# A decoder layer with a mixture of experts: two buffers of split weights, an earlier load, and router products of un-normalised sums

**Trace summary.** How to read it: one execution, slowest core, us unless ns; L and a number is a source line. 1 busy time by engine, 2 the same in 40 slices (tenths; PEclk the granted TensorE clock), 3 DMA queues, 4 the chain that set the end, 5 groups by cost and what they waited for, 6 DMA issues and landing times.

```text
span 1133.3 us, 20233 instructions
## 1 busy us (share of the span) xinstructions
PE 960.3 (85%) x8120; PEld 501.7 (44%) x8121; DVE 403.7 (36%) x995; ACT 273.2 (24%) x427; POOL 20.3 (2%) x50
## 2 busy tenths in 40 slices
PE   8999999997689979666959959696996999969974
PEld 8898999742235524111414314141441444423431
DVE  6877777742123322111313212121331333212324
ACT  6645364411112211011212211121221222111211
POOL 4000000100000000000000000000000000000000
PEclk9999999998889989878989989898998999989988
DMA  9762358999998999999999999999999999999996
GB/s 357 273 242 94 131 230 364 377 436 426 436 430 345 437 427 430 435 429 430 436 429 431 433 430 431 435 429 431 435 429 431 435 429 431 434 430 430 436 419 259
DMA packets 22546, 442.48 MB, mean 390 GB/s; under 512 B 2800, under 2 KB 4336, under 8 KB 6640
## 3 DMA queue, kind: packets, MB, share of 16 engines
q1 hardware_dynamic: 22368, 441.72, 92.0%
q10 hardware_dynamic: 144, 0.26, 0.1%
HBM read 440.34 MB, written 1.05 MB: 389 GB/s over the span
## 4 chain that ended last, share of the span: by engine, by line
DMA 67%; PE 28%; DVE 3%; ACT 1%; issue 1%; SPq 1%; DVEq 0%; ACTq 0%
DMA ring<-in_w_gu 50%; DMA ring<-in_w_dn 17%; PE bank L992 6%; PE bank L640 4%; PE bank L641 4%; PE bank L642 4%; PE bank L1034 4%; DMA ring<-in_w_in 1%; PE bank L907 1%; PE bank L892 1%; DVE split L1273 0%; PE bank L713 0%; DVE ring L1340 0%; PE bank L865 0%; PE bank L690 0%
## 5 line engine op out<-in xcount | busy, mean ns | idle before, releaser
L992 PE MATMUL bank<-ring,arena 128*32 128x512 f32 x3136 | 406.9, 656 | 124.7 <-DMA ring<-in_w_gu 124.7
L992 PEld LDWEIGHTS bank<-ring,arena 128*32 128x32 f32 x3136 | 139.1, 119 | 359.9 <-issue 186.5
L1034 PE MATMUL bank<-ring,arena 128*32 128x512 f32 x1568 | 182.1, 594 | 29.5 <-DMA ring<-in_w_dn 29.5
L1639 DVE TENSOR_SCALAR arena<-bank 128x256 f32<-128x256 f32 x49 | 20.8, 425 | 436.1 <-PE bank L992 436.1
L1240 ACT ACTIVATE arena<-arena 128x256 f32<-128x256 f32 x49 | 20.5, 418 | 454.0 <-DVE arena L1639 454.0
L1034 PEld LDWEIGHTS bank<-ring,arena 128*32 128x32 f32 x1568 | 65.7, 109 | 109.2 <-issue 81.5
L640 PE MATMUL bank<-split 128*128 128x256 f32 (+1 forms) x352 | 109.1, 310 | 4.0 <-DVE split L1286 1.4
L641 PE MATMUL bank<-split 128*128 128x256 f32 (+1 forms) x352 | 107.1, 304 | 0.0
L642 PE MATMUL bank<-split 128*128 128x256 f32 (+1 forms) x352 | 107.0, 304 | 0.0
L1246 ACT ACTIVATE arena_split<-bank,arena 128x512 fp32r<-128x512 f32 x49 | 33.7, 688 | 202.5 <-PE bank L1034 202.5
L1273 DVE TENSOR_TENSOR split<-ring,split 128x1024 fp32r<-128x1024 f32 x57 | 69.9, 1226 | 18.8 <-ACT split L1074 18.7
(11 more groups left out here) (283 smaller groups left out, 762.3 us busy)
## 6 DMA issues: line engine op xcount, KB each, us to landing
ring<-in_w_gu SPq DMA_DIRECT2D x61, 4096.0 KB, 28.9
ring<-in_w_dn SPq DMA_DIRECT2D x29, 4096.0 KB, 21.9
ring<-in_w_in SPq DMA_DIRECT2D x10, 2048.0 KB, 9.1
ring<-in_w_dn SPq DMA_DIRECT2D x8, 1024.0 KB, 16.5
ring<-in_w_gu SPq DMA_DIRECT2D x5, 1024.0 KB, 23.9
ring<-in_w_branch SPq DMA_DIRECT2D x2, 2048.0 KB, 8.4
ring<-in_w_dn SPq DMA_DIRECT2D x2, 2048.0 KB, 8.9
ring<-in_w_gu SPq DMA_DIRECT2D x2, 2048.0 KB, 8.8
```

The costliest lines, as they stand in the source:

```text
L992: last = pe.matmul(bank[0][SLOTS * q:SLOTS * (q + 1), :], xgT[:, c % 2, c // 2, :], piece(PIECES_E * step + k)[:, o:o + 512], start=(c == ...
L1034: last = pe.matmul(bank[2][r:r + SLOTS, :], actT[:, f % 2, SLOTS * (f // 2):SLOTS * (f // 2 + 1)], piece(PIECES_E * step + GU_PIECES)[:, f ...
```

**Old kernel.**

- median of 3 runs: 1135.04 us (1134.83 to 1136.75)
- the profiled execution: 1135.03 us, its span 1133.3 us
- TensorE matmul busy: 85% of the span, granted clock 0.937
- VectorE, ScalarE, GpSimd busy: 36%, 24%, 2%
- read from HBM: 440.34 MB, 389 GB/s over the span
- chain that ended last: DMA 67%, TensorE 28%, VectorE 3%, ScalarE 1%

**Reference program.**

```python
h = layer_norm(DN_ALPHA * h + mix, ln1_g[l], ln1_b[l])   # mix = hybrid_mixer(...) @ w_o
# moe_ffn:
logits = (xt @ w_router + b_router).astype(jnp.float32)   # 32 experts
top_v, top_e = lax.top_k(logits, TOP_K)                   # top 4
gate = jax.nn.softmax(top_v, axis=-1)
gu = xb @ w_gu[e] + b_gu[e]                               # 1024 x 2048 per expert
return act @ w_dn[e] + b_dn[e]                            # 1024 x 1024 per expert
```

**Change tried.** SPLITS becomes 2. The first MB of expert 1's second piece, whose memory the third buffer had covered, is loaded as soon as the piece whose semaphore it shares has landed, instead of after the mix's end; the 4 MB of expert 1's first piece still come at the mix's end. The router's products are made of the sums in front of the norm: with the sum z, its mean m and 1/std r, the logits are r (z W) - r m (column sums of W) + constant. So TensorE transposes z as soon as VectorE has made it, multiplies with the router's weights as the stationary operand (eight chunks in four column groups, so that a 128x128 block of four partial sums comes out), ScalarE copies that block, and one more matmul with fold, a matrix of four stacked 32x32 identities, adds the four up and turns them. VectorE multiplies by r and adds the rest. GpSimd makes fold and two rows of column sums. ScalarE normalises all four quarters of h after it has taken the partial sums, and the gather waits for it. The names of new semaphores are left out here.

```diff
@@ -69,7 +69,7 @@
...
 
-SPLITS = 3
+SPLITS = 2
 TAIL = ["Y0", "Y1", "Y2", "O0", "Y3", "O1", "Y4", "O2", "Y5", "O3", "Y6", "Y7", "O4", "O5", "O6", "O7"]
@@ -292,7 +292,9 @@
...
         gpg = take(TT * 64).rearrange("p (a r) -> p a r", a=TT)
-        gpgT = take(T).rearrange("p (a t) -> p a t", a=TT)[0:64]
+        gpgT_words = take(T)
+        gpgT = gpgT_words.rearrange("p (a t) -> p a t", a=TT)[0:64]
+        lgT = gpgT_words.rearrange("p (a t) -> p a t", a=TT)
         iota_e = take(E)
@@ -307,11 +309,14 @@
...
         own = take(ITEMS)
+        wr_bs, fold = ownT[:, 0:2 * E], own[:, 0:E]
         local_words = take(TT * ITEMS)
...
         ones_f = local_words[:, 0:P]
-        wr_b = take(E)
-        igate = take(TT * ITEMS).rearrange("p (a i) -> p a i", a=TT)
+        igate_words = take(TT * ITEMS)
+        igate = igate_words.rearrange("p (a i) -> p a i", a=TT)
+        lg_const, lg_sum = igate_words[:, 0:E], igate_words[:, E:2 * E]
+        lg_add = igate_words[:, 2 * E:4 * E].rearrange("p (a e) -> p a e", a=TT)
         slot1 = take(TT * E).rearrange("p (a e) -> p a e", a=TT)
@@ -490,11 +495,12 @@
...
 
+            sp.wait_ge(piece_in[1], 16)
+            load_part(1, 1, 0, MID // 2, piece_in[1])
+
             sp.wait_ge(mix_ps, 2 * TT)
...
             load_part(1, 0, 0, PIECE_WORDS, piece_in[0])
-            sp.wait_ge(piece_in[1], 16)
-            load_part(1, 1, 0, MID // 2, piece_in[1])
 
@@ -600,17 +606,20 @@
...
             link(pool.tensor_tensor(wr_parts, wr[:, :, :], l1b.unsqueeze(2).to_broadcast([P, KC, E]), ALU.mult))
-            pool.tensor_tensor(wr[:, :, :], wr[:, :, :], l1g.unsqueeze(2).to_broadcast([P, KC, E]), ALU.mult)
+            pool.tensor_tensor(fold, ident[:, 0:E], ident[:, E:2 * E], ALU.add)
+            link(pool.tensor_tensor(wr[:, :, :], wr[:, :, :], l1g.unsqueeze(2).to_broadcast([P, KC, E]), ALU.mult))
             pool.memset(ones_f, 1.0)
-            for half in (4, 2):
-                link(pool.tensor_tensor(wr_parts[:, 0:half, :], wr_parts[:, 0:half, :], wr_parts[:, half:2 * half, :], ALU.add))
-            pool.tensor_tensor(wr_b, wr_parts[:, 0, :], wr_parts[:, 1, :], ALU.add).then_inc(wr_sb, 1)
+            for k, source_parts in enumerate((wr_parts, wr)):
+                link(pool.tensor_tensor(wr_parts[:, 0:4, :], source_parts[:, 0:4, :], source_parts[:, 4:8, :], ALU.add))
+                pool.tensor_tensor(fold, fold, ident[:, (2 + k) * E:(3 + k) * E], ALU.add)
+                link(pool.tensor_tensor(wr_parts[:, 0:2, :], wr_parts[:, 0:2, :], wr_parts[:, 2:4, :], ALU.add))
+                link(pool.tensor_tensor(wr_bs[:, k * E:(k + 1) * E], wr_parts[:, 0, :], wr_parts[:, 1, :], ALU.add))
+            pool.memset(nb_step[:, 0:1], -1.0).then_inc(wr_sb, 1)
             kw = dict(allow_small_or_imprecise_dtypes=True, channel_multiplier=0)
...
             pool.iota(iota_item, pattern=[[1, ITEMS]], base=0, **kw)
-            pool.memset(nb_step[:, 0:1], -1.0)
             pool.iota(nb_step[:, 1:], pattern=[[SLOTS, T // SLOTS - 1]], base=SLOTS, **kw)
@@ -846,27 +855,30 @@
...
                 for g in range(2):
-                    if tt == 1 and g == 0:
-                        pe.wait_ge(hat_dve, 1)
-                    else:
-                        pe.wait_ge(hat_act, 2 * tt + g + 1 - tt)
+                    pe.wait_ge(z_sum, 2 * tt + g + 1)
                     for c in range(4):
...
                     last.then_inc(hT_ps, 1)
-                pe.wait_ge(wr_sb, 1)
-                pe.matmul(bank[tt][:, 0:E], ones_f, wr_b, start=True, stop=False)
+                if tt == 0:
+                    pe.wait_ge(wr_sb, 1)
+                    pe.matmul(bank[1][:, 2 * P:2 * P + 2 * E], ones_f, wr_bs, start=True, stop=True).then_inc(const_ps, 1)
+
+            for tt in range(TT):
+                if tt == 1:
+                    pe.wait_ge(const_sb, 1)
                 for c in range(KC):
                     if c % 4 == 0:
-                        if tt == 1 and c == 0:
-                            keep_busy(8, 4)
                         pe.wait_ge(hT_a, 2 * tt + c // 4 + 1)
-
-                    last = pe.matmul(bank[tt][:, 0:E], hT[:, c, tt * P:(tt + 1) * P], wr[:, c, :],
-                                     start=False, stop=(c == KC - 1))
-                last.then_inc(lg_ps, 1)
-                if tt == 0:
-                    keep_busy(14, 4)
+                    g = c % 4
+                    last = pe.matmul(bank[tt][E * g:E * (g + 1), 0:P], wr[:, c, :], hT[:, c, tt * P:(tt + 1) * P],
+                                     start=(c < 4), stop=(c >= 4))
+                last.then_inc(part_ps, 1)
+                keep_busy(8, 4)
+
+            for tt in range(TT):
+                pe.wait_ge(part_sb, tt + 1)
+                pe.matmul(bank[tt][:, P:P + E], lgT[:, tt, :], fold, start=True, stop=True).then_inc(lg_ps, 1)
 
@@ -931,6 +943,7 @@
...
 
+            pe.wait_ge(hat_act, 2 * TT)
             pe.wait_ge(pick_sb, 1)
@@ -1205,18 +1218,22 @@
...
 
+            def take_partial(tt):
+                sc.wait_ge(part_ps, tt + 1)
+                sc.copy(lgT[:, tt, :], bank[tt][:, 0:P]).then_inc(part_sb, 1)
+
             first_std(0)
-            normalise(0, 0)
-            normalise(0, 1)
-
             for tt in range(TT):
...
                             bank[4 + 2 * tt + g][:, :].rearrange("p (c t) -> p c t", t=P)).then_inc(hT_a, 1)
-                if tt == 0:
-                    first_std(1)
-                    normalise(1, 1)
+            first_std(1)
+            take_partial(0)
+            take_partial(1)
+            for tt in range(TT):
+                for j in range(2):
+                    normalise(tt, j)
             for tt in range(TT):
@@ -1523,13 +1540,20 @@
...
                 hs = h[:, tt, j * 512:(j + 1) * 512]
-                link(v.scalar_tensor_tensor(out=hs, in0=hs, scalar=ALPHA, in1=bank[2 * tt + j][:, :],
-                                            op0=ALU.mult, op1=ALU.add))
+                v.scalar_tensor_tensor(out=hs, in0=hs, scalar=ALPHA, in1=bank[2 * tt + j][:, :],
+                                       op0=ALU.mult, op1=ALU.add).then_inc(z_sum, 1)
+                v.wait_ge(z_sum, 2 * tt + j + 1)
                 link(v.bn_stats(bn6[:, 12 * tt + 6 * j:12 * tt + 6 * j + 6], hs))
...
                 v.tensor_scalar(lrstd[:, tt:tt + 1], lstat[:, 2 * tt + 1:2 * tt + 2], LN_EPS, None, ALU.add).then_inc(var1, 1)
+                if tt == 1:
+                    v.wait_ge(br_in, 16)
+                    v.wait_ge(const_ps, 1)
+                    v.tensor_tensor(lg_const, bank[1][:, 2 * P:2 * P + E], br, ALU.add)
+                    v.tensor_copy(lg_sum, bank[1][:, 2 * P + E:2 * P + 2 * E]).then_inc(const_sb, 1)
+                    v.wait_ge(const_sb, 1)
                 v.wait_ge(std1, tt + 1)
@@ -1541,13 +1565,16 @@
...
             first_statistics(1)
-            v.tensor_scalar(h[:, 1, 0:512], h[:, 1, 0:512], lstat[:, 2:3], lrstd[:, 1:2], ALU.subtract, ALU.mult).then_inc(hat_dve, 1)
-
-            v.wait_ge(br_in, 16)
+            v.wait_ge(rstd1, TT)
+            for tt in range(TT):
+                link(v.scalar_tensor_tensor(out=lg_add[:, tt, :], in0=lg_sum, scalar=lshift[:, tt:tt + 1], in1=lg_const,
+                                            op0=ALU.mult, op1=ALU.add))
+
             v.wait_ge(iotas, 1)
...
                 v.wait_ge(lg_ps, tt + 1)
-                link(v.tensor_tensor(lg[:, tt, :], bank[tt][:, 0:E], br, ALU.add))
+                link(v.scalar_tensor_tensor(out=lg[:, tt, :], in0=bank[tt][:, P:P + E], scalar=lrstd[:, tt:tt + 1],
+                                            in1=lg_add[:, tt, :], op0=ALU.mult, op1=ALU.add))
                 link(v.max(top8[:, tt, :], lg[:, tt, :]))
```

More of the change, by code:

```diff
@@ L377, in build @@
         y_sb = sem("y_sb"); y_sum = sem("y_sum"); y_hi_sb = sem("y_hi_sb"); var1 = sem("var1"); std1 = sem("std1"); h1_sb = sem("h1_sb")
-        rstd1 = sem("rstd1"); hat_act = sem("hat_act"); hat_dve = sem("hat_dve"); wr_sb = sem("wr_sb")
+        rstd1 = sem("rstd1"); hat_act = sem("hat_act"); z_sum = sem("z_sum"); const_ps = sem("const_ps"); const_sb = sem("const_sb"); part_ps = sem("part_ps"); part_sb = sem("part_sb"); wr_sb = sem("wr_sb")
         hT_a = sem("hT_a"); lgmax = sem("lgmax"); gexp_sb = sem("gexp_sb")
```

**Forecast.** TensorE paces the part before the first expert (223.71 us), expert-weight transfers follow and shift one to one. Sum 9.0 + 0.7 + 1.3 + 0.2 = 11.2 us on 1135.03 gives 1146.2, range 1141.5 to 1150.5, chance 0.85.

**Outcome.** The edit cost 1.2% of the run time.

The changed kernel takes 1148.52 us (median, 1146.95 to 1150.70), the kernel before, on the same chip, 1135.57. The ratio is 1.0117, 95% interval 1.0105 to 1.0129: +13 us where +11.2 was forecast. The profiled execution took 1149.96 us with a span of 1148.2, 14.9 more than the span of before.

A forecast was written before the change was run, and what follows sets the result against it.

The forecast's parts named there:

- (a): Start: unit 2's subtraction falls behind block 0's slow conv taps, and units 3 and 4 wait too; +3.6 us.
- (b): Conv blocks, units 5 to 9: 4.22 + 3.2 = 7.42 against 5.76 us, in two rounds; +3.3 us.
- (c): Units 10 to 18: gate activations before unit 12's cast +1.6, VectorE's list +1.6, a dropped wait -1.4 us.
- (d): Units 40 to 42: the gates' sigmoids delay a cast and its subtraction; +0.7 us.
- (e): Last unit: with two buffers it starts later and ends at 210.4 instead of 209.1; +1.3 us.
- router, to the first expert: Both token halves arrive together, VectorE takes them in turn: second mask 219.8 against 218.32, +1.5, of which 1.3 counted elsewhere.
- from there to the end: Expert part: a later first expert shifts the whole weight stream one to one, experts at 29.1 us as before.
- a unit that starts from a stop takes 3.2: TensorE's units of split weights: from a stop 3.2 us, semaphore included, against a steady 2.88 us.
- if the taps of block 0 miss the selects, -2.2: Start: low end of the range, block 0's conv taps not running against GpSimd's selects; -2.2 us.
- The rival by which two buffers suffice: Front part: idle time of ScalarE and VectorE covers all stalls but the last unit's and router's; 1136.5 us, chance 0.05.
- The clock rival: Gap at unit 2 drops TensorE to 1.2 GHz for three units, +5 us: 1151 to 1152; chance 0.07.
- The early MB: Load issued before the mix's end, delaying the 4 MB behind it: worth 0, bounds -0.5 and +0.7 us.

The follow-up runs named there:

- e5: Changed kernel plus 18 filler matmuls on TensorE between the first and second mask's matmuls; 1148.41 us, ratio 1.0116 to the kernel before.
- e7: Changed kernel with GpSimd's constants (its selects) started only after VectorE finishes block 0's conv taps; 1149.32 us, ratio 1.0117 to the kernel before.
- e4: Changed kernel with the next unit's split put ahead of the block's own work in the eight conv steps; 1140.28 us, ratio 1.0042.
- e1: Kernel before with SPLITS = 2 and nothing else; 1150.11 us, ratio 1.0143.
- e2: Changed kernel with three buffers and the load order of before, leaving the new router alone; 1134.62 us, ratio 0.9995 to the kernel before.
- e3: Changed kernel with the early MB loaded behind the mix again, as before; 1149.48 us, ratio 1.0125 to the kernel before.
- e10: Changed kernel as it is, run again beside e11 on the same chip; 1148.99 us, ratio 1.0116 to the kernel before.
- e11: The kernel of e3 (changed kernel, load order of before) run again beside e10; 1149.88 us, ratio 1.0130 to the kernel before.
- e9: e5 plus five filler products in TensorE's wait before unit 2 and two more ahead of unit 0; 1147.45 us, ratio 1.0106.
- e8: Changed kernel with three buffers, load order of before, 18 fillers between the masks and the split first in conv blocks; 1134.68 us, ratio 0.9998.

**Why the prediction was right or wrong.**

The stalls and their places were right and the time lies in the range, but what the stalls do to TensorE's clock was missed, and the first expert starts at 238.50 where 235 was named. The loss is 12.95 us (1148.52 - 1135.57) for the 11.2 forecast, and 14.9 in the profiled execution. By the steps of the forecast, changed kernel against before, each mark's gain minus the one ahead of it:

| step | forecast | profiled run | e5 (clock 1.00 at both places) |
|---|---|---|---|
| (a) up to unit 5 | +3.6 | +5.05 | +3.14 |
| (b) units 6 to 9 | +3.3 | +3.53 | +3.52 |
| (c) units 10 to 18 | +2.1 | +2.03 | +2.02 |
| (d) units 19 to 43 | +0.7 | +0.81 | +0.72 |
| (e) up to the mix's end | +1.3 | +1.49 | +1.48 |
| router, to the first expert | +0.2 | +1.88 | +0.42 |
| from there to the end | 0 | +0.1 | +0.5 |

(For (c) the 2.1 is what its taken sum of 9.0 leaves after (a) and (b). e5 has the code of the changed kernel up to the masks; that its clock held at unit 2 is the luck of that execution.)

- **(a)** Its two parts were as written: the subtraction done at 18.4, TensorE started at 18.46. The term is mis-sized by what follows: "a unit that starts from a stop takes 3.2" held in e5 (18.00 to 21.21) and not in the changed kernel, where unit 2 took 4.7 (18.41 to 23.10) with a granted clock of 0.50 from 20 to 22 us. Its low end, "if the taps miss the selects, -2.2", was wrong: in e7 they miss them, and later taps meet them.
- **(b)** 4.22 + 3.2 against 5.76 was the right sum; e4 shows that it is the work ahead of the split that breaks the cover. The rival by which two buffers suffice is out: e1 has only that edit and is 1.4% slower. The Trainium skill's page Trainium Kernel Development and Optimization (Best Practices) advises to double-buffer so that transfers overlap with compute; here engines fill the buffers, not transfers, and with two of them the kernel is slower (1150.11 us in e1). Two buffers come within 0.5 us of sufficing up to unit 9 if the refill is first in the lists (e4).
- **(c) to (e)** came out within 0.2 us each. In the last unit TensorE restarts at 217.62 and VectorE's chain takes the same 5.98 us (218.70 to the end of the last sum at 224.68).
- **Router.** This is the step that missed most. The forecast laid the two top-4 chains one behind the other and priced that at VectorE: the second mask is done 13.35 us later than before (231.67 against 218.32), with 12.91 at the mix's end, so +0.44 for the +0.2 forecast. What it did not look at was TensorE in the meantime: a wait of 1.72 us between the masks, where the longest wait of the kernel before was 0.40. All seven kernels profiled with the new router and no filler there (changed, e2, e3, e4, e7, e10, e11) show a granted clock near 0.50 behind it; the four with the filler and the two with the old router show 1.00. Up to the first expert it costs 1.5 us with two buffers and 0.65 with three, where it lasts half as long (219.3 to 222.7 us in e2, 231.1 to 237.9 in the changed kernel).
- **The clock rival** was right in kind and wrong in size and place. It was priced at one stretch of three units at unit 2, +5; its own sum, 3 x 2.88 half hidden, gives 4.3. The runs show +1.5 to 1.9 at unit 2 and +1.5 in front of the first expert in the profile. TensorE's timeline in unit 2 of the changed kernel, at either clock:

```profile
18.80 0.28 PE L651 MATMUL bank<-split 128*128 128x256 f32 x1
18.92 0.28 PE L649 MATMUL bank<-split 128*128 128x256 f32 x1
...
20.15 0.41 PE L651 MATMUL bank<-split 128*128 128x256 f32 x1
20.37 0.41 PE L649 MATMUL bank<-split 128*128 128x256 f32 x1
```

  One starts every 0.12 us or every 0.21 (19.94 to 22.50 for twelve), so that a whole unit of 24 would take about 5.1 us at the low clock by these rows, not the 5.76 of the forecast, and here the low clock covers part of one. The Trainium skill (TensorE: Matmul & The Clock Gate, HAM oscillation) has it that gaps between bursts bring the low clock back; it tells of waits for transfers. The trace agrees at both places, but not at each wait: behind e5's of 2.99 us at unit 2 and behind those of 1.42 to 1.53 us in the conv blocks the clock stayed at 1.00. At the masks the filler shows the wait to be the cause; at unit 2 no run shows it (e9 missed its aim). Both places together take the forecast's 11.2 to 14.6, near the 14.9 of the profiled execution; other runs of the same kernel are up to 3 us shorter.
- **The expert part** shifts one to one within 2 us: 909.0 to 911.0 us from the first expert on, the longest where the low clock reaches into it. **The early MB** at 0 is not refuted at the load, but the medians with the late load are 0.9 and 1.0 us higher, outside the forecast's +0.7.

The step that failed: the forecast's sum treated TensorE's rate behind each new wait as the steady one, at no cost. The runs show 1.5 us for it in front of the first expert, and 1.5 us at unit 2 where the clock fell there.

**What to carry to other kernels.**

A buffer can be taken away where the refill's latency fits under what is left, as in units 5 to 9 of e4. Ask what stands ahead of the refill in each engine's list, and put the refill first before counting buffers (8 of 13 us here). With buffers in plenty the same reordering can lose: in e8 the mix ends 0.8 us later, though the time is the same within its interval. When a change opens a wait on TensorE, price the matmuls behind it at both clocks, above all where they stand right ahead of the critical start: 18 fillers in such a wait gave back 1.5 us with two buffers and 0.65 with three in the profile, and 0.1 and 0.5 in the medians, which the spread of the runs does not tell from nothing.

**What the runs showed of the hardware.**

- VectorE's taps are slow wherever they meet GpSimd's selects: three take 3.10 us beside them and 1.52 alone (14.08 and 18.33 in the changed kernel), and when e7 moved the selects, the slow taps moved along (2.94 at 20.89). The Trainium skill (SBUF — State Buffer, SBUF: two separate sides) speaks of a port pair that the two engines share as an exclusive lock; the added 1.6 us fit that, though no run here tells waiting from sharing.
- Executions of the changed kernel differ by up to 3.9 us in time (1146.80 to 1150.70, with e10), and the profiled ones differ at the start: unit 0 is done between 11.7 us (e9) and 12.9 us (changed), and the low clock lies at different places in it. The kernel before has its slow matmuls there too, up to 11 us, though no low clock is on record that early:

```profile
9.75 0.41 PE L640 MATMUL bank<-split 128*128 128x256 f32 x1
```

- At unit 2 every kernel with two buffers and the old order waits, and six of the eight fall to 0.50 near it (changed, e1, e3, e9, e10, e11, with waits of 1.90 to 3.36 us); e5 (2.99) and e7 (1.03) do not, so the length of the wait alone does not decide it. The four kernels with three buffers and e4 have no wait at unit 2 and keep 1.00 there. The drop can come behind the wait: in the changed kernel TensorE restarts at 18.46 and its matmuls slow down at 19.5, in e2 at 217.28 and 219.3.
